# Hybrid decoder layer on eight cores: own tile 0 taken first in the attention stage

### Which function is being tuned?

```python
def block_fn(qb):                       # 128 queries
    t = qb * 128 + arange(128)
    # compressed branch: softmax over the visible compressed blocks
    s_c = where(ok_c, q @ k_cmp * scale - slope * d_c, NEG_INF)
    p_c = where(ok_c, softmax(s_c), 0.0);   o_c = p_c @ v_cmp
    # importance of each 64-token block, forced blocks first, top 16 kept
    imp = einsum('bgrtn,nj->bgtj', p_c, overlap)
    causal = blk <= t // 64
    forced = (blk == 0) | (blk == t // 64) | (blk == t // 64 - 1)
    imp = where(causal, imp + 1e4 * forced, -1.0)
    top_val, top_idx = top_k(imp, 16);      ok_blk = top_val >= 0
    o_s = softmax(where(ok_s & ok_blk, s_s, NEG_INF)) @ v_sel[top_idx]
    # sliding window of 512
    o_w = softmax(where(ok_w, s_w, NEG_INF)) @ v_win
    return g0 * o_c + g1 * o_s + g2 * o_w
```

### What was edited?

Tile 0 moves to the front of the order. For a tile whose candidate blocks are at most 16 (`every_block`, only tile 0) the mask is computed from the causal table t1 alone, ahead of its compressed chunks and heads, and the heads leave out the importance sum. Tile 0's chunks and heads are laid between its units, ahead of the front of tile 3. The buffers of parity 0 (MQ0, KW0, vwb0), mb, the two mask tables and t1t are allocated before the own-tile stage, zeroed there by GpSimd, and loaded there by SyncE's queue. The other query buffers (MQ1) are zeroed by GpSimd and VectorE at the start of attention. The views used by the MLP stage move by 64 elements, and POS, the places of the residual tiles, is permuted.

```diff
+            m.MQ0 = [sb("MQ0_%d" % g, [128, 8, 512], BF16, att) for g in range(2)]
+            m.KW0 = [sb("KW0_%d" % g, [128, 5, 128], BF16, att) for g in range(2)]
+            m.vwb0, m.mb = sb("vwb0", [128, 6, 132], BF16, att), sb("mb", [128, 8, 128], BF16, att)
+            m.WMr, m.CMr = sb("WMr", [128, 7, 128], BF16, att), sb("CMr", [128, 7, 128], BF16, att)
+            m.t1t = sb("t1t", [128, 256], F32, att)
...
# own-tile stage, SyncE
+            if n == 9:
+                load_tables(e, m)
+            if n == 11:
+                e.wait_ge(g_kc, 8)
+                e.wait_ge(d_qt[0], 64)
+                load_tile0(e, m)
# own-tile stage, GpSimd
+        for g in range(2):
+            e.memset(m.MQ0[g][:].rearrange("p a n -> p (a n)").bitcast(F32), 0.0).then_inc(g_kc, 1)
+            e.memset(m.KW0[g][:], 0.0).then_inc(g_kc, 1)
+        e.memset(m.vwb0[:, 5, :], 0.0).then_inc(g_kc, 1)
+        e.memset(m.mb[:], 0.0).then_inc(g_kc, 1)
...
+def load_tables(e, m):
+    for j, (i, cc) in enumerate(CM_ROWS):
+        e.dma_start(out=m.CMr[:, j, :], in_=m.cmask_d[i, :, cc, :]).then_inc(m.d_tab, 16)
+    e.dma_start(out=m.WMr[:, 0, :], in_=m.wm_d[:, 1, 0, :]).then_inc(m.d_tab, 16)
+    e.dma_start(out=m.WMr[:, 1, :], in_=m.wm_d[:, 1, 4, :]).then_inc(m.d_tab, 16)
+    e.dma_start(out=m.WMr[:, 2:7, :], in_=m.wm_d[:, 0, :, :]).then_inc(m.d_tab, 16)
+
+def load_tile0(e, m):
+    for g in range(2):
+        b, a = 64 * g, 64 * (1 - g)
+        for ka in (0, 7):
+            e.dma_start(out=m.MQ0[g][b:b + 64, ka, :], in_=m.qt_scr[0, b:b + 64, :]).then_inc(m.d_la0, 16)
+            e.dma_start(out=m.MQ0[g][a:a + 16, ka, :], in_=m.auxq_d[0, g, :, ka, :]).then_inc(m.d_la0, 16)
+        e.dma_start(out=m.KW0[g][a:a + 16, :, :], in_=m.auxw_d[0, :, :, :]).then_inc(m.d_la0, 16)
...
+    e.dma_start(out=m.t1t[:], in_=m.t1_d[0, :, :]).then_inc(m.d_la0, 16)
...
# attention
-    ORDER = [3] + list(range(15, 3, -1)) + [2, 1, 0]
+    ORDER = [0, 3] + list(range(15, 3, -1)) + [2, 1]
...
+    def every_block(k):
+        return 2 * (8 * ORDER[k] + 8) <= 16
+
     def front(k):
+        if every_block(k):
+            return ([("topk", k, 0), ("topk", k, 1), ("mask", k, 0), ("mask", k, 1)]
+                    + [("chunk", k, ci) for ci in range(NCH[k])] + [("head", k, h) for h in range(8)])
...
+    FIRST = [s for s in front(0) if s[0] in ("topk", "mask")]
+    LATER = [s for s in front(0) if s[0] not in ("topk", "mask")]
...
-                steps = [("outT", k - 1, 0), ("outT", k - 1, 1), ("mixT", k - 1, 0)] if k >= 1 else []
+                steps = [("outT", k - 1, 0), ("outT", k - 1, 1), ("mixT", k - 1, 0)] if k >= 1 else list(LATER)
...
     def sp_load_a(e, k):
-        if k == 0:
-            e.wait_ge(v_z, 5)
         if k == 1:
-            e.wait_ge(g_z, 6)
+            e.wait_ge(v_z, 1)
+            e.wait_ge(g_z, 4)
...
-        for s in front(0):
+        for s in FIRST:
             pe_step(e, s)
...
# VectorE, in a head of tile 0
+                if every_block(k):
+                    after_own()
+                    e.tensor_copy(out=rsc[:, 8 + r:9 + r], in_=rsc[:, 4 + r:5 + r]).then_inc(f_rel, 1)
# VectorE, the mask of tile 0
+            if what == "topk" and every_block(k):
+                a = 64 * (1 - n) + 32
+                e.wait_ge(d_la[p], LA[k])
+                e.tensor_scalar(out=mb[:, :, a:a + 32], in0=t1t[:].rearrange("p (a c) -> p a c", c=32), scalar1=0.0, scalar2=NEG,
+                                op0=ALU.is_lt, op1=ALU.mult).then_inc(v_topk, 1)
...
+        for s in FIRST:
+            step(s)
+        zero_mq(e, 0).then_inc(v_z, 1)
```

More of the change, by code:

```diff
@@ L247, in build @@
             nc.all_engine_barrier()
+            m.MQ0 = [sb("MQ0_%d" % g, [128, 8, 512], BF16, att) for g in range(2)]
[3 more added lines that the diff above has]
+            m.t1t = sb("t1t", [128, 256], F32, att)
+            m.d_tab, m.d_la0 = sem("at_d_tab"), sem("at_d_la0")
             with ExitStack() as st:
@@ L262, in ffn_views @@
     x1 = m.big[:].rearrange("p (i d) -> p i d", d=D)
-    w1 = m.vreg[:, 4356:8452].rearrange("p (k n) -> p k n", k=8)
-    mix = [m.vreg[:, 8452 + j * 1024:9476 + j * 1024].rearrange("p (k t) -> p k t", k=8) for j in range(4)]
-    w2st = [m.vreg[:, o:o + 2048].bitcast(F32) for o in (0, 2048, 12548, 14596)]
+    w1 = m.vreg[:, 4420:8516].rearrange("p (k n) -> p k n", k=8)
+    mix = [m.vreg[:, 8516 + j * 1024:9540 + j * 1024].rearrange("p (k t) -> p k t", k=8) for j in range(4)]
+    w2st = [m.vreg[:, o:o + 2048].bitcast(F32) for o in (0, 2048, 12612, 14660)]
     return x1, w1, mix, w2st
 OWN_AT = list(range(15, -1, -1))
-POS = [2, 3, 4, 5, 6, 10, 11, 12, 13, 14, 1, 9, 7, 8, 0, 15]
+POS = [3, 4, 5, 6, 11, 12, 13, 14, 2, 10, 1, 9, 7, 8, 0, 15]
 NPRE = 8
@@ L1323, in stage_own @@
     dve(nc.vector)
+def load_tables(e, m):
[11 more added lines that the diff above has]
+        e.dma_start(out=m.KW0[g][a:a + 16, :, :], in_=m.auxw_d[0, :, :, :]).then_inc(m.d_la0, 16)
+    for (off, s0, n) in ((0, 124, 4), (4, 0, 1)):
+        for g in range(2):
+            b = 64 * g
+            e.dma_start(out=m.KW0[g][b:b + 64, off:off + n, :],
+                        in_=m.kw_scr[s0:s0 + n, b:b + 64, :].rearrange("s p t -> p s t")).then_inc(m.d_la0, 16)
+        e.dma_start(out=m.vwb0[:, off:off + n, :], in_=m.vw_scr[s0:s0 + n, :, :].rearrange("s p d -> p s d")).then_inc(m.d_la0, 16)
+    e.dma_start(out=m.t1t[:], in_=m.t1_d[0, :, :]).then_inc(m.d_la0, 16)
 CM_ROWS = ((2, 0), (2, 1), (1, 0), (0, 7), (1, 7), (14, 7), (15, 7))
@@ L1344, in stage_attn @@
     NPT = 4
[L1345 to L1350, removed]
+    MQ = [m.MQ0, [sb("MQ1_%d" % g, [128, 8, 512], BF16, st) for g in range(2)]]
+    KW = [m.KW0, [sb("KW1_%d" % g, [128, 5, 128], BF16, st) for g in range(2)]]
+    vwb = [m.vwb0, sb("vwb1", [128, 6, 132], BF16, st)]
+    mb, WMr, CMr, t1t = m.mb, m.WMr, m.CMr, m.t1t
     SC = [m.pairs[0], m.pairs[1]]
@@ L1356, in stage_attn @@
     attn = [sb("attn%d" % p, [128, 8, 64], F32, st) for p in range(2)]
-    t1t = sb("t1t", [128, 256], F32, st)
     PTc = sb("PTc", [128, 8, 1024], BF16, st)
@@ L1373, in stage_attn @@
     g_acc, g_wo, g_mul = sem("at_g_acc"), sem("at_g_wo"), sem("at_g_mul")
-    d_la, d_lb = [sem("at_d_la0"), sem("at_d_la1")], [sem("at_d_lb0"), sem("at_d_lb1")]
+    d_la, d_lb = [m.d_la0, sem("at_d_la1")], [sem("at_d_lb0"), sem("at_d_lb1")]
     d_out = [sem("at_d_out0"), sem("at_d_out1")]
-    d_tab, v_z, g_z = sem("at_d_tab"), sem("at_v_z"), sem("at_g_z")
+    d_tab, v_z, g_z = m.d_tab, sem("at_v_z"), sem("at_g_z")
     p_s, a_e, p_o, v_osb = sem("at_p_s"), sem("at_a_e"), sem("at_p_o"), sem("at_v_osb")
     p_f, f_rel, v_topk, v_at, v_c = sem("at_p_f"), sem("at_f_rel"), sem("at_v_topk"), sem("at_v_at"), sem("at_v_c")
-    ORDER = [3] + list(range(15, 3, -1)) + [2, 1, 0]
+    ORDER = [0, 3] + list(range(15, 3, -1)) + [2, 1]
     CH = [[7] + [c for c in cmp_chunks(i) if c != 7] for i in ORDER]
@@ L1446, in step_ready @@
             r = max(bank_free[b] for b in uses(st_))
-            if what == "chunk":
+            if what == "chunk" and k >= 1:
                 r = max(r, start[k - 1] + 8.0)
@@ L1554, in plan @@
                         vec.append(s)
-                        if s[0] == "head" and s[2] % 4 == 3:
+                        if s[0] == "head" and s[2] % 4 == 3 and not every_block(s[1]):
                             dve += 3.2
@@ L1573, in stage_attn @@
     SLOT, BEFORE, VEC = plan()
-    FS = [s for s in front(0) if s[0] != "topk"] + [s[1] for sl in SLOT for s in sl if s[0] == "piece" and s[3]] + LAST
+    FS = [s for s in FIRST if s[0] != "topk"] + [s[1] for sl in SLOT for s in sl if s[0] == "piece" and s[3]] + LAST
     FI = {s: f for f, s in enumerate(FS)}
@@ L1623, in sp @@
     def sp(e):
[L1624 to L1629, removed]
         sp_gates(e, 0)
@@ L1640, in sp @@
                 e.wait_ge(d_out[0], 48)
-                e.wait_ge(d_out[1], 32)
+                e.wait_ge(d_out[1], 48)
                 for n in range(4):
@@ L1817, in act @@
     def act(e):
-        for s in front(0):
-            if s[0] == "chunk":
-                act_chunk(e, s)
         for n in range(NUN):
@@ L1827, in act, with zero_mq @@
             e.activation(out=PT[n % NPT][:], in_=SC[n % 2][:], func=AF.Exp).then_inc(a_e, 1)
[L1830 to L1834, removed]
+    def zero_mq(e, g):
+        return e.memset(MQ[1][g][:].rearrange("p a n -> p (a n)").bitcast(F32), 0.0)
     def pool_bias(e, n):
@@ L1870, in pool @@
     def pool(e):
-        e.memset(mb[:], 0.0).then_inc(g_z, 1)
-        zero(e, 1, g_z)
+        zero_mq(e, 1).then_inc(g_z, 1)
+        for g in range(2):
+            e.memset(KW[1][g][:], 0.0).then_inc(g_z, 1)
+        e.memset(vwb[1][:, 5, :], 0.0).then_inc(g_z, 1)
         pool_bias(e, 0)
@@ L1892, in dve @@
     def dve(e):
-        zero(e, 0, v_z)
-        e.wait_ge(g_z, 6)
         done = [0]
@@ L1935, in step @@
```

(15 more changed lines are left out.)

### What did one profiled run look like?

How to read it: one execution, slowest core, us unless ns; L and a number is a source line. 1 busy time by engine, 2 the same in 40 slices (tenths; PEclk the granted TensorE clock), 3 DMA queues, 4 the chain that set the end, 5 groups by cost and what they waited for, 6 DMA issues and landing times. The chain is left out here.

```text
span 2811.8 us, 46461 instructions; the slowest of 8 cores (2794.9 to 2811.8 us)
## 1 busy us (share of the span) xinstructions
PE 2446.2 (87%) x13480; PEld 1088.0 (39%) x13480; DVE 1184.9 (42%) x2642; ACT 1740.2 (62%) x2569; POOL 528.2 (19%) x436
## 2 busy tenths in 40 slices
PE   6698888888828999999999999998886688999999
PEld 2254444444403343444434444443332343333333
DVE  1445554554733031313313323433445356656665
ACT  0566666664517999999999999998874222111111
POOL 0113443430040000032431321330000111111110
PEclk8789989998959999999999999999998899999999
DMA  9899999994342010111121111110031331212102
GB/s 248 195 196 207 218 197 205 211 201 108 107 82 34 3 27 3 27 48 49 50 56 34 33 43 41 45 47 19 17 71 50 94 128 39 52 46 61 45 1 120
DMA packets 284279, 242.91 MB, mean 86 GB/s; under 512 B 208403, under 2 KB 241699, under 8 KB 283717
## 3 DMA queue, kind: packets, MB, share of 16 engines
q1 hardware_dynamic: 264518, 195.63, 29.6%
q0 software_dynamic: 19520, 44.31, 6.9%
HBM read 193.53 MB, written 25.45 MB: 78 GB/s over the span
## 5 line engine op out<-in xcount | busy, mean ns | idle before, releaser
L1827 ACT ACTIVATE PT<-bk 128x1024 bf16<-128x1024 f32 x1168 | 1137.9, 1023 | 165.7 <-PE bk L1684 104.6
L1684 PE MATMUL bk<-MQ,KTx 128*128 128x512 bf16 x2176 | 656.5, 382 | 24.6 <-DVE MQ L1971 17.1
L1703 PE MATMUL bk<-PT,Vreg 128*128 128x512 bf16 x2176 | 643.2, 379 | 11.8 <-DVE osb L1914 10.2
L2189 ACT ACTIVATE rst<-bk 128x512 f32<-128x512 f32 x128 | 76.3, 597 | 408.9 <-PE bk L2138 378.3
L1703 PEld LDWEIGHTS bk<-PT,Vreg 128*128 128x128 bf16 x2176 | 208.3, 97 | 283.6 <-issue 43.6
L544 PE MATMUL bk<-Wkv,xT 128*128 128x512 bf16 (+1 forms) x1024 | 237.8, 384 | 58.6 <-DMA xT<-xn 56.5
L1684 PEld LDWEIGHTS bk<-MQ,KTx 128*128 128x128 bf16 x2176 | 165.6, 98 | 253.2 <-issue 201.8
L2153 PE MATMUL bk<-W2b,hid 128*128 128x512 bf16 x1024 | 241.9, 378 | 21.8 <-DVE KTx L2259 16.0
L1930 DVE TENSOR_SCALAR rsc<-bk 128x1 f32<-128x1 f32 x128 | 19.9, 156 | 531.0 <-PE bk L1726 531.0
L2259 DVE TENSOR_TENSOR KTx<-bk,KTx 128x512 f32<-128x512 f32 x256 | 176.0, 691 | 81.6 <-PE bk L2153 64.4
L654 ACT ACTIVATE xjunk<-Woutb 128x1024 bf16<-128x1024 f32 x128 | 135.5, 1059 | 80.1 <-DMA Woutb<-xr 79.6
(11 more groups left out here) (235 smaller groups left out, 2910.6 us busy)
## 6 DMA issues: line engine op xcount, KB each, us to landing
Woutb<-xr SPq DMA_DIRECT2D x128, 512.0 KB, 5.5
wld<-w_ada POOLq DMA_DIRECT2D x64, 256.0 KB, 3.0
Vreg<-w_ff SPq DMA_DIRECT2D x32, 512.0 KB, 3.4
KTx<-xr SPq DMA_DIRECT2D x16, 512.0 KB, 5.8
out<-KTx SPq DMA_DIRECT2D x16, 512.0 KB, 2.6
KTx<-w_ada SPq DMA_DIRECT2D x2, 2048.0 KB, 18.2
xt_scr<-xT SPq DMA_DIRECT2D x16, 256.0 KB, 5.4
KTx<-w_in POOLq DMA_DIRECT2D x16, 256.0 KB, 7.6
```

The lines of the kernel that those rows point to most:

```text
L1684: mm = e.matmul(o, lhsT=lk, rhs=MQ[p][g][:, s_ // 16, :], start=True, stop=(mk is None))
L1703: mm = e.matmul(OB[g], lhsT=lv, rhs=PT[n % NPT][:, g * 512:(g + 1) * 512], start=(idx == 0), stop=(idx == nb - 1))
L1827: e.activation(out=PT[n % NPT][:], in_=SC[n % 2][:], func=AF.Exp).then_inc(a_e, 1)
```

### How fast was the old version?

| | us |
|---|---|
| median of 3 runs | 2829.43 |
| lowest, highest | 2828.61, 2896.9 |
| the profiled execution's own time | 2812.81 |
| its span, slowest core (core 5) | 2811.8 |
| spans of the eight cores | 2794.9 to 2811.8 |
| TensorE busy | 2446.2 (87%) |
| ScalarE busy | 1740.2 (62%) |
| VectorE busy | 1184.9 (42%) |
| exponentials of the units (1168 of them) | 1137.9, 1023 ns each |

### What happened to the run time?

Faster: a run takes 1.2% less time than it did.

The change is faster by 1.2%: the ratio of its runs to those of the kernel before is 0.9883, 95% interval [0.9845, 0.9921]. Of its four runs two (2868.7 and 2882.0 us) fell in the chip's disturbed state, in which one die's clock is lower, so its plain median says nothing; the other two took 2794.7 and 2800.8 us, beside 2828.6 to 2834.8 us before. Applied to 2829.4 us the ratio gives 2796 us, 33 us less. Predicted were 2804 us, 25 less. Timed once more beside the kernel before, the ratio was 0.9888 [0.9844, 0.9933].

What follows compares the result with a forecast made beforehand. The prediction took attention's start to be bound by tile 3's serial chain and its stretch by tile 15's front, not ScalarE; 0 - 38 + 11 + 2 = -25 us gave 2804 us, range 2784 to 2821.

Steps and rivals of the forecast that it cites:

- The start was held to gain nothing: Attention's start to tile 3's scores: 5 + 16 + 31.5 + 5 = 58 us as before, tile 0's 13 units riding along.
- The end was held to save 38 us: Last two tiles, 90.3 us before: tile 0 goes, tile 1 as last costs 43.9 + 8 = 52 us, saving 38.
- Tile 3's stretch was held to grow by 11 us: Tile 3's stretch, bound by tile 15's front: tile 0's output transposes, gating and mixT now stand ahead of it, +11 us.
- The own-tile stage was held to lose 2 us: Own-tile stage: twenty-seven more transfers issued there and memsets running beside it cost +2 us.
- The short mask was held to bring first scores after 5 us: Start of attention: tile 0's mask needs two vector operations, two small transposes, four casts; scores 5 us after the barrier.
- The way it could have ended slower: Extra transfers hold back own-tile stores, interleaved units stretch tile 3's chain to 85 us: 2839 us; over 2% slower 0.02.

### Why was the prediction right, and where its sizes were off?

The kernel became 1.2% faster (ratio 0.9883, interval 0.9845 to 0.9921); 0.9% was forecast, and 2796 us lies inside the range of 2784 to 2821. The main cause, in numbers: attention, on the median core, went from 1433.5 to 1401.2 us, and two separate parts of the change make that up. With the early zeroing and loading alone, in the old order, attention took 1415.6 us (17.9 less; ratio 0.9952, interval 0.9918 to 0.9986). With the new order and the short mask alone, loads at the start of attention as before, it took 1422.6 us (10.9 less; 0.9959, interval 0.9943 to 0.9974). Neither is the whole. The own-tile stage gave back 3.3 us.

On top of the early load, the new order without the short mask brought attention from 1415.6 to 1411.6 us (4.0 less), and the short mask from there to 1401.2 (10.4 less). In the mean over the eight cores the early load brings 20.9 us, order and short mask 12.6, and both together 33.4, so the two gains add up. Up to 3.4 us of the early load's part may belong to the cheaper float32 form of the zero fills (VectorE filled an MQ buffer in 1.76 us instead of 3.47, and two of these fills stood ahead of the loads); no run separates the two.

Point by point:

- **The start was held to gain nothing, and did not.** The forecast let tile 3's first exponential come about as late as before, since tile 0's chunks and heads go ahead of its chain. On the median core it came 57.4 us after the start of attention instead of 56.0. What stands behind that zero are two moves that cancel: the early load took 23.8 us off (first scores at 31.1 us instead of 54.9 in the kernel with the early load alone), and tile 0's own work put 25.2 us on (57.4 against that kernel's 32.2). The forecast added up the new chain and did not say that most of the gain would come from the load. Its sum for the start came out right by luck. It had 5 us to tile 0's scores, 16 for tile 0's chunks and heads, 31.5 for tile 3's own chain and another 5, where units are woven in: 58 in all. On core 5 tile 3's scores began 57.4 us after the start of attention, in steps of 6.2, 18.6 and 32.7 us. So tile 3's chain was stretched by 1.2 us and not by 5, and the steps ahead of it took 3.7 us longer than forecast. The 18.6 us are 2.5 until tile 0's first chunk, 6.1 for its two chunks, 8.1 for its eight heads and 1.9 for work of a unit behind them. The heads had been put at 9.5 us, from a row that shows one head only.
- **The end was held to save 38 us; it saved 44 (88.3 to 44.4), and this is the term that was most off.** The forecast charged tile 1, as the last tile, with what tile 0 took as the last one plus eight units: 52 us on core 5, measured 44.3. The units were about right, and the tail behind the last exponential was mis-sized: 23.9 us on core 5 before, 16.1 after (22.5 and 16.1 on the median core).

  The units first. The forecast counted tile 0's 43.9 us from its first scores, 2.0 us ahead of its first exponential, while tile 1's stretch begins with its exponential. The eight units took 10.3 us instead of 8 (from the first to the last exponential of the last tile 18.0 us before, 28.3 after). The two nearly cancel.

  Then the tail. The last value products stand in TensorE's order behind the mixT transposes of the tile before. In the old kernel TensorE sat idle for 3.92 us until VectorE had these ready, and the value products began 4.76 us after the start of the last exponential; in the new one they began after 0.45. Of these 4.3 us 3.1 were only moved: ScalarE now waits 4.03 us ahead of its last exponential, where it had waited 0.90. Another 1.7 us is the clock: the eight value products took 3.62 us right behind that idle time, with a granted clock of 0.50 (the 1.2 GHz level), and 1.89 us in the new kernel, with 0.92. Most of the rest is core 5's own: from the last mixT cast to the next stage 3.9 us against 2.2, where the median before was 2.5.

  That tile 1 hides the steps of the tile before it better because it has 21 units and tile 0 only 13 is argued from these rows; no run changed the last tile alone. Timeline of core 5 before, then after:

```profile
2193.80 1.02 ACT L1827 ACTIVATE PT<-bk 128x1024 bf16<-128x1024 f32 x1 [0.90 <-PE bk L1686]
...
2197.68 1.09 PE L1746 MATMUL bk<-ident_s,attn 128*128 128x128 f32 x4 [3.92 <-DVE attn L1996]
2198.56 3.62 PE L1703 MATMUL bk<-PT,vwb 128*128 128x512 bf16 x8
```

```profile
2171.99 0.96 PE L1789 MATMUL bk<-ident_s,attn 128*128 128x128 f32 x4
2172.34 1.02 ACT L1867 ACTIVATE PT<-bk 128x1024 bf16<-128x1024 f32 x1 [4.03 <-PE bk L1729]
2172.79 1.89 PE L1746 MATMUL bk<-PT,vwb 128*128 128x512 bf16 x8
```

- **Tile 3's stretch was held to grow by 11 us; it grew by 12.2 (59.6 to 71.8).** Tile 0's output steps stand ahead of tile 15's front in the plan. On core 5 that front's first chunk started 7.7 us after tile 3's first exponential before (843.65 against 835.9), and 16.9 us after it in the new kernel, directly behind the mixT cast:

```profile
843.65 0.38 PE L1711 MATMUL bk<-MQ,KC 128*128 128x512 bf16 x1
```

```profile
855.42 0.68 PE L1783 MATMUL bk<-ident_s,osb 65*128 65x65 f32 x8 [0.64 <-DVE otmp L2034]
...
860.36 0.63 PE L1789 MATMUL bk<-ident_s,attn 128*128 128x128 f32 x4 [1.48 <-DVE attn L2042]
862.04 0.58 PE L1754 MATMUL bk<-MQ,KC 128*128 128x512 bf16 x1 [1.05 <-DVE mixT L2048]
```

  That the stretch is as long as this chain, and not as its units, is shown by putting tile 4 (45 units) in tile 3's place (37): 71.9 us against 71.8.
- **The own-tile stage was held to lose 2 us, to transfers and memsets together; it lost 3.3, and to the memsets alone.** With GpSimd's memsets held until VectorE's copies were done, the stage took 109.2 us against 109.4 before and 112.7 with the change, the 27 extra transfers still in it.
- **The short mask was held to bring first scores after 5 us; it was 6.2.** With the full top-k instead they came at 27.8 us, and attention took 1411.6 us, so the short mask is worth 10.4 us.
- **The way it could have ended slower** (stores held back by the extra transfers, tile 3's chain stretched to 85 us) did not come up: the transfers cost nothing visible, and tile 3's first exponential came at 57.4 us.

The forecast's sum was 0 - 38 + 11 + 2 = -25 us. The sum in the stages is +1.4 at the start, +12.2 for tile 3, -2 from tile 15's first exponential to tile 1's, -43.9 at the end, +3.3 in the own-tile stage, -1.1 in the MLP stage: -30 us. So the end gave 6 us more than forecast and two stretches that the forecast left out gave 3, while the start, tile 3's stretch and the own-tile stage together cost 4 us more than forecast. The -30 us stand beside -33 by the timed runs, whose interval runs from -22 to -44 us. What the other 3 us are, if they are anything, these runs do not tell.

### What carries over to other kernels?

Where the pacing engine idles through a serial chain that can't be shortened, look for a small, independent piece of work that is exposed somewhere else and lay it there; it costs there too (here, against the kernel with the early load alone, 25 us at the start and 10 in the next tile, for 44 at the end), so add up both places before believing the move. Without its shortened mask the moved piece brought only 4 us, with it 14: what is laid into a chain-bound stretch should have as short a chain of its own as can be had. Look at what the last piece of a pipeline has to hide: here TensorE sat idle for 3.92 us ahead of the last value products, for the output steps of the tile before. And where a stretch is bound by its chain, units put into it are free: eight of them cost that stretch 0.1 us, though the longer front of their tile cost 3.7 us elsewhere.

### What did the runs show of the hardware?

GpSimd's memsets and VectorE's bf16 copies held each other up here. The copies of 64x1024 bf16 in the own-tile stage take 0.42 us each; beside the memsets two took 2.00 us each, and the twelve together 10.9 instead of 6.1. The memsets lost time too: the 128x640 fill took 0.91 us beside the copies and 0.63 with the copies done before it. GpSimd's rows of those microseconds, core 6 of the change:

```profile
690.33 1.91 POOL L1093 MEMSET MQ<- 128x2048 f32 x1
692.18 0.91 POOL L1094 MEMSET KW<- 128x640 bf16 x1
693.04 2.08 POOL L1093 MEMSET MQ<- 128x2048 f32 x1
695.06 0.91 POOL L1094 MEMSET KW<- 128x640 bf16 x1
```

The trace has the 2.00 us copy from 690.52 to 692.52, right across the first memset, which ended at 692.24. The Trainium skill, SBUF — State Buffer, section "Who interferes with whom", says that a VectorE copy in a two-port mode and a GpSimd instruction lock each other out of a shared pair of ports for a whole instruction. The trace agrees: this copy ended 0.28 us after the memset that it overlapped, and each of the first six copies ended 0.27 to 0.28 us after the end of a memset, whether that memset had taken 0.9 us or 2.1.

A zero memset of the same bytes costs half when it is written as float32: 128x4096 bf16 took 3.47 us on VectorE before, 128x2048 float32 took 1.76 us after, both to fill one MQ buffer. The Trainium skill, VectorE: DVE Perf Modes, section "Zero memsets can be issued as uint32 (trn2)", says the time goes by elements and not by bytes, and the trace agrees.
